# First two output weight tiles split into high and low parts at two units inside the first block's attention

**Profile.** The page is one execution under the profiler, slowest core; times in us unless marked ns, Lnnn a source line. Parts: engine busy times, 40 slices in busy tenths (PEclk is TensorE's granted clock), DMA queues, the critical chain, the costliest instruction groups (busy, mean ns, idle before and its releaser), DMA issues.

```text
span 2837.7 us, 34408 instructions
## 1 busy us (share of the span) xinstructions
PE 2749.4 (97%) x12970; PEld 2215.1 (78%) x12970; DVE 1763.6 (62%) x2590; ACT 1112.4 (39%) x1534; POOL 62.4 (2%) x38
## 2 busy tenths in 40 slices
PE   8999999999999999999999999999999999979996
PEld 6888878686788887888878687788887878767875
DVE  6566656673665657556556573666658644478986
ACT  4121233675421214121233575421215443357775
POOL 0000000000000000000000000000000000011221
PEclk9999999999999999999999999999999999989998
DMA  7223243300423223222243100423322212279996
GB/s 201 89 89 98 93 83 83 62 2 27 134 89 106 101 89 104 89 89 90 93 91 83 40 1 27 134 89 98 109 96 76 78 60 75 101 267 360 382 366 232
DMA packets 245317, 324.40 MB, mean 114 GB/s; under 512 B 68480, under 2 KB 214024, under 8 KB 232800
## 3 DMA queue, kind: packets, MB, share of 16 engines
q1 hardware_dynamic: 237872, 309.83, 33.6%
q0 software_dynamic: 5584, 11.02, 1.4%
q10 hardware_dynamic: 1760, 2.23, 0.2%
HBM read 317.28 MB, written 14.16 MB: 117 GB/s over the span
## 4 chain that ended last, share of the span: by engine, by line
PE 87%; DVE 5%; DMA 2%; issue 2%; ACT 1%; DVEq 1%; SPq 1%; ACTq 0%; POOLq 0%
PE score L953 11%; PE score L954 11%; PE score L955 11%; PE acc L1297 8%; PE acc L1006 7%; PE acc L984 5%; PE acc L985 5%; PE acc L986 5%; PE score L1485 4%; PE acc L1066 3%; PE score L1045 3%; PE acc L1485 2%; PE turn L1054 2%; DMA arena<-in_expert_w_gate 1%; PE acc L1217 1%
## 5 line engine op out<-in xcount | busy, mean ns | idle before, releaser
L2166 DVE SCALAR_TENSOR_TENSOR x_T<-acc,x_T 128x512 f32<-128x512 f32 x352 | 243.1, 690 | 404.5 <-PE acc L986 404.2
L953 PE MATMUL score<-h_hi,gate_hi 128*128 128x512 f32 x704 | 275.6, 391 | 5.9 <-DVE gate_lo L2071 5.8
L953 PE MATMUL score<-h_hi,up_hi 128*128 128x512 f32 x704 | 275.5, 391 | 0.0
L954 PE MATMUL score<-h_lo,gate_hi 128*128 128x512 f32 x704 | 275.1, 391 | 0.0
L955 PE MATMUL score<-h_hi,gate_lo 128*128 128x512 f32 x704 | 274.9, 390 | 0.0
L955 PE MATMUL score<-h_hi,up_lo 128*128 128x512 f32 x704 | 273.9, 389 | 0.0
L954 PE MATMUL score<-h_lo,up_hi 128*128 128x512 f32 x704 | 273.9, 389 | 0.0
L984 PE MATMUL acc<-hid_hi,down_hi 128*128 128x512 f32 x640 | 250.4, 391 | 2.0 <-DVE x_T L2166 1.7
L986 PE MATMUL acc<-hid_hi,down_lo 128*128 128x512 f32 x640 | 249.1, 389 | 0.0
L985 PE MATMUL acc<-hid_lo,down_hi 128*128 128x512 f32 x640 | 249.1, 389 | 0.0
L1666 ACT ACTIVATE exp_tile<-probs 128x512 f32<-128x512 f32 x88 | 50.8, 625 | 407.8 <-DVE probs L2137 407.8
(11 more groups left out here) (469 smaller groups left out, 5889.8 us busy)
## 6 DMA issues: line engine op xcount, KB each, us to landing
weights<-in_ffn_w_gate SPq DMA_DIRECT2D x44, 1024.0 KB, 5.4
weights<-in_ffn_w_up SPq DMA_DIRECT2D x44, 1024.0 KB, 5.4
weights<-in_ffn_w_down SPq DMA_DIRECT2D x44, 1024.0 KB, 5.6
arena<-in_expert_w_gate SPq DMA_DIRECT2D x32, 1024.0 KB, 6.3
arena<-in_expert_w_up SPq DMA_DIRECT2D x32, 1024.0 KB, 7.1
weights<-in_expert_w_down SPq DMA_DIRECT2D x30, 1024.0 KB, 6.1
weights<-in_w_in SPq DMA_DIRECT2D x23, 1024.0 KB, 5.4
weights<-in_w_out SPq DMA_DIRECT2D x6, 1024.0 KB, 5.1
```

The costliest lines, as they stand in the source:

```text
L953: mm(ps, hi[:, kc, cols], h_hi[:, kc, :], start=kc == 0, stop=False, skip_group_check=True)
L954: mm(ps, hi[:, kc, cols], h_lo[:, kc, :], start=False, stop=False, skip_group_check=True)
L2166: V.scalar_tensor_tensor(x_T[:, c, :], acc[c % 2][:, :], 0.25, x_T[:, c, :], ALU.mult, ALU.add).then_inc(acc_free[c % 2], 1)
```

**Starting point.**

| what | before |
|---|---|
| median of 3 runs | 2842.35 us (2839.9 to 2842.84) |
| the profiled execution, its own time | 2839.53 us |
| its span in the profile | 2837.7 us |
| TensorE busy | 2749.4 us (97%) |
| VectorE busy | 1763.6 us (62%) |
| ScalarE busy | 1112.4 us (39%) |
| TensorE waiting for `out_lo`, both layers | 4.7 us, 2 times |

**Computes.**

```python
def mla_attention(...):                        # 6 heads
    sc = (einsum(qn, k_nope) + einsum(qp, k_pe)) * scale
    p = masked_softmax(sc, pos[None, :] <= qpos[:, None])
    return einsum('bhqk,bkhd->bqhd', p, v)

def nsa_attention(...):                        # 6 heads, three branches each
    o = g[..., 0:1] * o_cmp + g[..., 1:2] * o_sel + g[..., 2:3] * o_win

def stick_breaking_attention(q, k, v):         # 4 heads
    log_beta = jax.nn.log_sigmoid(z)
    log_rem = jnp.where(strict, jax.nn.log_sigmoid(-z), 0.0)
    suffix = lax.cumsum(log_rem, axis=3, reverse=True) - log_rem
    a = jnp.where(strict, jnp.exp(log_beta + suffix), 0.0)
    return einsum('bhqk,bkhd->bqhd', a, v)

# mixer output: concat(mla, nsa, stick) @ w_out[l], added to x
```

**Change tried.** The splits of the first two of four output weight tiles (j = 0 and 1) move from behind the attention units into the unit loop, on both engines: tile 0 at the end of step 38 and tile 1 at the end of step 56. The splits of tiles 2 and 3 stay where they were. The change holds for both layers.

```diff
+SPLIT_AT = {38: 0, 56: 1}
...
-            def attend(l, per, u0, n_units, info, fr, fbase, head0, dest, sink):
+            def attend(l, per, u0, n_units, info, fr, fbase, head0, dest, sink, split_out):
...
                         evac_turn(n)
                     if n >= 2:
                         head_out(n - 2)
+                    if n in SPLIT_AT:
+                        split_out(SPLIT_AT[n])
...
-                attend(l, NU, 0, NU, unit_info, l, BM, T_LIN, o_T, False)
-
                 def split_out(j):
                     ld = P_LOAD[j]
                     act.wait_ge(w_loaded[ld % 3], at(l, 16 * SLOT_DMAS[ld % 3], 16 * (NSL + sum(MIX_DMAS[ld % 3:ld + 1:3]))))
                     if j >= 2:
                         act.wait_ge(acc_full, mix_full(l, OUT_T["p", 2 * j - 3] + 1))
                     fn(out_hi[j % 2][:, :], slot[ld % 3][:, 0:1536], ACT.Copy).then_inc(out_hi_ready, 1)
+
+                attend(l, NU, 0, NU, unit_info, l, BM, T_LIN, o_T, False, split_out)
...
-                split_out(0)
                 logs(0)
-                split_out(1)
                 logs(1)
...
                     u = info(n)
                     if u["end"] and u["head"] % 2 == 0 and u["head"] >= 2:
                         out_low(u["head"] // 2 - 1)
+                    if n in SPLIT_AT:
+                        split_out(SPLIT_AT[n])
                 out_low(5)
...
-                attend(l, NU, 0, NU, unit_info, False)
+                def split_out(j):
+
+                    dve.wait_ge(out_hi_ready, at(l, 4, j + 1))
+                    V.tensor_tensor(out_lo[P_LOAD[j] % 3][:, :], slot[P_LOAD[j] % 3][:, 0:1536], out_hi[j % 2][:, :],
+                                    ALU.subtract).then_inc(out_split, 1)
+
+                attend(l, NU, 0, NU, unit_info, False, split_out)
...
-                split_out(0)
                 softplus(0)
                 add_out("p", 0)
-                split_out(1)
                 add_out("p", 1)
```

More of the change, by code:

```diff
@@ L2209, in slices, with attend @@
                 down(NSL - 1, True)
-            def attend(l, per, u0, n_units, info, sink):
+            def attend(l, per, u0, n_units, info, sink, split_out):
                 def maxima(n):
```

**Forecast.** TensorE was taken to bound the kernel where the change acts. Stalls of 14 us plus 2 us of slow matmuls less 7 us of gain made 9 us on 2842.35 us, about 2851 us, range 2843 to 2858 us.

**Outcome.** New time over old: 1.0044, so close to no change.

| what | before | after |
|---|---|---|
| median of 8 runs each | 2841.12 us (2834.85 to 2844.28) | 2853.11 us (2847.21 to 2855.62) |
| ratio, 95% interval | | 1.0044 (1.0033 to 1.0055) |
| span of the profiled execution | 2837.7 us | 2852.1 us |
| TensorE busy | 2749.4 us | 2756.7 us |
| VectorE, ScalarE busy | 1763.6, 1112.4 us | 1763.3, 1111.8 us |

The kernel became slower by 12 us, 0.44%. VectorE and ScalarE are busy for as long as before.

A forecast was written before the change was run, and what follows sets the result against it.

The forecast's parts named there:

- The stall: In the unit loop, VectorE goes on 4.05 us late; TensorE stalls about 3.6 us per split, 14 us in all.
- the lost time would not be given back: In the unit loop after a split, VectorE is too busy to give back the time TensorE stalled.
- The slow clock behind the stalls: After each TensorE stall in the unit loop, some slow matmuls may follow; 2 us added in all.
- The gain behind the units: Behind attention, removed waits and a clock staying at 1.00 give 7 us of gain in all.
- TensorE's two waits for the low half: Behind attention, once per layer before the first projection matmul: both waits go, about 2.2 us each, 4.4 us in all.
- a clock that stays up: Behind attention, if the granted clock stays at 1.00 instead of 0.83, up to 1.7 us more returns per layer.

**Why the prediction was right.**

The forecast was 2851 us, slower, and the time is 2853.11 us. The mechanism was right. The sizes were less so: in the traces the stall was 1.3 us cheaper than forecast, the slow clock behind it 4.8 us dearer and the gain 1.8 us smaller, 14.3 us in place of 9 us. That the time came within 2.1 us of the forecast is in part luck: the medians differ by 12.0 us only (interval 9.4 to 15.6 us, 0.33% to 0.55%), where the two profiled executions differ by 14.4 us, and the kernel before, run more often, came out 1.2 us below the 2842.35 us on which the forecast stood.

**The stall: right in mechanism, a little too dear.** The forecast said that VectorE would wait for ScalarE's copy inside the unit loop and then subtract, would go on 4.05 us late, and with 0.45 us of lead would stall TensorE by 3.6 us per tile, 14 us for four. The main cause of the slowdown is this serial handoff: VectorE stood idle for 2.2 us and worked for 1.76 us, and TensorE, which had not idled in the unit loop before, idled for 2.77 us at each of the four splits. Varied one at a time, at the full clock: with only ScalarE's copies in the loop, the unit stretches of both layers took 162.7 us, as before the change (162.8 us), and the kernel took 2833.5 us. With VectorE's wait for them added, but no subtraction, they took 169.3 us, 1.65 us more per tile. With both halves in the loop but the subtraction two steps later, so that nothing had to be waited for, they took 168.5 us, 1.45 us more per tile. Wait and subtraction together took 19.5 us for four tiles, 4.9 us per tile, and this holds the slow clock too.

What the handoff alone costs can be estimated from the trace. VectorE was 3.9 us late at the first unit behind the split and 3.62 us at the second, where its lead (the time from VectorE's end on a unit to TensorE's turning of it, in the kernel before) was 0.45 us; less that lead, TensorE would have been 3.2 us late per tile at the full clock, 12.7 us for four in place of 14 us. The same working fits the run with the wait alone: VectorE was 1.96 us late at the second unit (5.15 us behind unit 57, 608.72 to 613.87, in place of 3.19 us), and 1.96 - 0.45 = 1.5 us, where 1.65 us was measured; the two parts tried apart add up to 3.1 us. The idle time that the trace shows, 2.77 us, is less than 3.2 us, since TensorE stalled already at the first unit, where VectorE's lead was 1.0 us; the rest of the wait would have come at the second, and slow matmuls covered it. The forecast also held that the lost time would not be given back: with the first tile alone moved, the two undisturbed stretches behind took 13.12 and 13.13 us, as before the change.

**The slow clock behind the stalls: right in kind, far too small.** The forecast added 2 us in all. TensorE was busy for 8.2 us longer in the unit stretches, and by the estimate above 19.5 - 12.7 = 6.8 us of the loss is due to the clock and not to the handoff. (The two figures differ because TensorE's busy time also grows a little where it is held up at the full clock: by 0.4 us per tile with the wait alone.) This is the term that was mis-sized most. After each idle time of 2.77 us the granted clock fell to its lower level; in the four pairs of stretches from a split on, TensorE was busy for 1.5 to 2.9 us longer than before. Right behind three of the four stalls, four turning matmuls took 1.11 us or 1.12 us in place of 0.60 us, and behind the fourth the next four took 1.06 us. While TensorE then worked without another wait, they came back from 1.11 over 0.93 to 0.60 us. The Trainium skill says in "TensorE: Matmul & The Clock Gate", under "The HAM clock gate", that a throttled clock is the default and that activity releases it; the trace agrees: each of these drops followed idle time, and the full clock came back while TensorE was busy. In the runs where TensorE idled in the unit loop for only 1.1 to 1.2 us at a time, the clock stayed at 1.00 there.

**The gain behind the units: 7 us forecast, 5.2 us in the traces.** TensorE's two waits for the low half, 4.7 us, are gone, as forecast, but only 3.6 us of that arrived (two times 1.8 us, from 68.41 to 66.60 us in the layer without a slow clock): there TensorE's idle time fell from 2.48 to 0.25 us, but it was busy for 0.42 us longer (66.35 against 65.93 us) at the full clock, and no run shows why. Of the 1.7 us per layer for a clock that stays up, 1.6 us came in the first layer only, because the kernel before had its full clock in the second layer of the profiled run. The gain is all from the first tile: with the second tile left behind the loop, the stretch there took 66.65 us, against 66.62 us with both moved, and the whole kernel took 2844.2 us, 8.9 us less than with both. The second tile's split was never waited for, so moving it had only a cost.

The terms give 12.7 + 6.8 - 5.2 = 14.3 us in the two profiled executions, where 14 + 2 - 7 = 9 us were forecast.

**What stays open.** The kernel with only ScalarE's copies in the loop is 7 us faster than the kernel before by the ratio, but its unit stretches and the stretches behind them account for only 3.2 us between the two profiled executions (162.67 + 135.31 us against 162.77 + 138.42 us). Another 2.5 us lies between the layers, in code that neither changes (915.7 against 913.2 us). The kernel before had a slow clock there, just ahead of the second layer's units, and this kernel had none; the windows of 40 us, first the kernel before:

```profile
1560.00:1600.00 40.00, 34.94 (x157) 21.72 (x156) 18.53 (x53) 16.29 (x41) 0.00 (x0) 0.91 0.25 70
```

```profile
1558.00:1598.00 40.00, 34.37 (x176) 21.95 (x176) 20.39 (x61) 17.52 (x46) 0.00 (x0) 1.00 0.24 70
```

The changed kernel took 915.6 us for the same part, and the kernels with the wait alone, with the subtraction two steps later and with the first tile alone 913.2 us. Whether the clock there differs by chance or with the kernel, one profile of each can't show. So a difference of 2 or 3 us between two profiled executions need not come from the unit loop.

**What to carry to other kernels.**

Before work is put into a software pipeline, ask on each engine how far it leads the one behind it, and whether the new piece makes it wait for an engine that runs later in the same step: here a handoff inside one step cost 4.9 us per tile (an estimated 3.2 us of it the handoff itself, the rest the slow clock behind it), where the same two instructions, set two steps apart, cost 1.4 us. Price a stall with the clock that falls behind it: here that was half as much again. Move only the piece that somebody waited for; the second tile brought nothing and paid the full price again. And try the halves apart: ScalarE's half was free in the loop (2833.5 us for the kernel), VectorE's was not.

**What the runs showed that was not expected.**

ScalarE, busy for 9.5 of 13.1 us in such a stretch, took a copy of 1.48 us at next to no cost. Its own exponential came 0.48 us late and was back in step one stretch later (12.69 against 13.12 us, at full clock in both), while TensorE was busy throughout and lost nothing.

Idle times of TensorE of nearly equal length had unequal effects: after a wait of 2.2 us the kernel before ran slow matmuls (0.63 in place of 0.39 us) in its first layer, and after one of 2.5 us none in its second; behind four stalls alike in the changed kernel it was busy for 1.9, 1.8, 2.9 and 1.5 us longer. What a gap costs in slow matmuls is therefore a range, not a number: from nothing to under 3 us here.
